# Expert weights of a two-block model: two up tiles in one 2 MB transfer

**Profiler page.** The page is one execution under the profiler, slowest core; times in us unless marked ns, Lnnn a source line. Parts: engine busy times, 40 slices in busy tenths (PEclk is TensorE's granted clock), DMA queues, the critical chain, the costliest instruction groups (busy, mean ns, idle before and its releaser), DMA issues. The chain is left out here.

```text
span 2173.9 us, 38831 instructions
## 1 busy us (share of the span) xinstructions
PE 2070.3 (95%) x15492; PEld 1737.7 (80%) x15492; DVE 1270.5 (58%) x2412; ACT 946.6 (44%) x1724; POOL 124.9 (6%) x115
## 2 busy tenths in 40 slices
PE   8999999999999999998999899998999999999997
PEld 7988888998978988888999888888556765568553
DVE  5465667565667776778665775777114931178211
ACT  5545544545554453446443544444014630065111
POOL 0100000010000024021000005012000000000000
PEclk9999999999999999999999999999999999999999
DMA  6443334444337444346554444339999999999997
GB/s 198 151 136 101 98 98 140 145 144 136 113 123 163 142 152 131 106 137 219 172 191 137 138 147 145 107 118 346 392 421 420 421 413 420 420 421 407 409 420 310
DMA packets 257818, 489.49 MB, mean 225 GB/s; under 512 B 35256, under 2 KB 208216, under 8 KB 223720
## 3 DMA queue, kind: packets, MB, share of 16 engines
q1 hardware_dynamic: 252112, 484.39, 61.6%
q0 software_dynamic: 656, 1.80, 0.2%
q10 hardware_dynamic: 4872, 0.81, 0.2%
HBM read 485.91 MB, written 1.05 MB: 224 GB/s over the span
## 5 line engine op out<-in xcount | busy, mean ns | idle before, releaser
L1356 PE MATMUL bank<-memr 128*128 128x256 f32 (+3 forms) x7056 | 896.6, 286 | 28.4 <-DVE memr L2417 9.7
L1356 PEld LDWEIGHTS bank<-memr 128*128 128x128 f32 (+2 forms) x7056 | 855.5, 185 | 58.8 <-issue 16.3
L2417 DVE TENSOR_TENSOR memr<-mem_low,memr 128x1024 fp32r<-128x1024 f32 (+3 forms) x328 | 400.0, 1238 | 63.8 <-ACT memr L1864 63.1
L1864 ACT CAST memr<-mem_low 128x1024 fp32r<-128x1024 f32 (+3 forms) x328 | 333.3, 1032 | 112.7 <-PE bank L1356 109.8
L1252 DVE SCALAR_TENSOR_TENSOR mem_high<-mem_high,bank 128x128 f32<-128x128 f32 (+1 forms) x88 | 28.0, 318 | 273.4 <-ACT mem_high L1053 273.4
L1053 ACT ACTIVATE mem_high<-bank 128x128 f32<-128x128 f32 (+1 forms) x88 | 26.7, 304 | 348.1 <-PE bank L869 322.8
L869 PE MATMUL bank<-mem_tail,mem_low 128*64 128x256 f32 x1088 | 127.5, 387 | 2.9 <-DMA mem_tail<-in_moe 2.3
L869 PEld LDWEIGHTS bank<-mem_tail,mem_low 128*64 128x64 f32 x1088 | 77.9, 139 | 54.2 <-issue 17.3
L660 PE MATMUL bank<-memr 128*128 128x256 f32 x960 | 115.6, 281 | 3.1 <-DVE memr L2436 3.1
L869 PE MATMUL bank<-mem_ring,mem_low 128*64 128x256 f32 x992 | 113.7, 381 | 3.7 <-DMA mem_ring<-in_moe 3.7
L660 PEld LDWEIGHTS bank<-memr 128*128 128x128 f32 x960 | 114.3, 189 | 3.5 <-issue 3.5
(11 more groups left out here) (367 smaller groups left out, 2815.6 us busy)
## 6 DMA issues: line engine op xcount, KB each, us to landing
mem_tail<-in_moe SPq DMA_DIRECT2D x132, 1024.0 KB, 15.4
mem_ring<-in_moe SPq DMA_DIRECT2D x128, 1024.0 KB, 16.2
mem_low<-in_w_in SPq DMA_DIRECT2D x112, 1024.0 KB, 5.2
mem_tail<-in_ffn_w SPq DMA_DIRECT2D x18, 1024.0 KB, 8.6
mem_low<-in_w_out SPq DMA_DIRECT2D x16, 1024.0 KB, 5.3
mem_low<-in_w_branch SPq DMA_DIRECT2D x12, 1024.0 KB, 5.0
mem_high<-in_ffn_w SPq DMA_DIRECT2D x12, 1024.0 KB, 8.1
mem_low<-in_w_branch SPq DMA_DIRECT2D x16, 512.0 KB, 3.5
```

Of the source, the lines that this page charges most:

```text
L1356: ins = pe.matmul(out(bank), lhsT, rhs, start=((k, i) == order[0] and not half), stop=((k, i) == order[-1]), skip_group_check=half is not ...
L1864: cp(high, raw).then_inc(*sig("w_high", i))
L2417: st(V.tensor_tensor(low, raw, high, ALU.subtract), sig("w_split", i))
```

**Old kernel.**

- time, median of 3: 2174.63 us (2174.55 to 2176.81)
- profiled execution: 2175.69 us, span 2173.9 us
- TensorE (PE) busy: 2070.3 us, 95%
- VectorE (DVE), ScalarE (ACT) busy: 1270.5 us, 946.6 us
- HBM read: 485.91 MB
- expert tiles issued: 132 + 128 to two parts of the ring, 1024 KB each, median 15.4 and 16.2 us from issue to landing

**Task.**

```python
def swiglu(h, w1, w3, w2):
    return (jax.nn.silu(h @ w1) * (h @ w3)) @ w2

def moe_ffn(h, router_w, w1, w3, w2):
    logits = (h @ router_w).astype(jnp.float32)
    top_vals, top_idx = lax.top_k(logits, TOP_K)
    top_w = jax.nn.softmax(top_vals, axis=-1)
    gate = jnp.sum(jax.nn.one_hot(top_idx, N_EXPERTS, dtype=jnp.float32) * top_w[..., None], axis=-2)
    out = jnp.zeros_like(h)
    for e in range(N_EXPERTS):
        out = out + gate[..., e:e + 1].astype(h.dtype) * swiglu(h, w1[e], w3[e], w2[e])
    return out
```

**Change tried.** The host lays the two up tiles of a group side by side, so that a partition's row is 16 KB, and one transfer of 2 MB brings both. The ring's 12 MB become four places for pairs and four for down tiles. The four extra places take pairs 4 and 5 once (the second of them as two transfers of 1 MB), and these are issued after down tile 3. A later pair waits until TensorE is done with both tiles of the pair that had its place; a down tile waits for the down tile four groups earlier. The computation is the same.

```diff
-RAW = 12
+PAIRS = 4
+RAW = 3 * PAIRS
...
+LOAD_ORDER = [n for n in range(TILES) if TILE_ORDER[n][1] != 1]
+LOAD_ORDER.sort(key=lambda n: (FIRST if PAIRS <= TILE_ORDER[n][0] < PAIRS + HI // 2 and TILE_ORDER[n][1] == 0 else n, n))
...
-        def slot_of(n):
-
-            return n if n < FIRST else (n - FIRST) % RAW
+        def pair_of(g):
+
+            return g if g < PAIRS + HI // 2 else (g - PAIRS - HI // 2) % PAIRS
+
+        def raw_tile(n, singles=single, pairs=pair, rest=(wide_hi[:, 0:4096], last_raw)):
+
+            g, j = TILE_ORDER[n]
+            if j == 2:
+                return singles[g % PAIRS]
+            k = pair_of(g)
+            if k > PAIRS:
+                return rest[1][j]
+            return (rest[0] if k == PAIRS else pairs[k])[:, 2048 * j:2048 * (j + 1)]
...
         def moe_sync(sp):
 
+            def weights(expert, i, c, j):
+
+                lo, f = (0, 4096) if j < 2 else (P * 4096, 2048)
+                if i == 0:
+                    return a["moe"][0, c, lo:lo + P * f].rearrange("(p f) -> p f", f=f)
+                return a["moe"][bass.DynSlice(expert[i], 1), c, lo:lo + P * f].rearrange("o (p f) -> (o p) f", f=f)
+
             def body(p, learn):
                 expert = {0: 0}
-                for n in range(TILES):
+                for n in LOAD_ORDER:
...
-                    if n < FIRST:
-                        sp.wait_ge(family("m_done"), p * (TILES + FIRST) + n + 1)
+                    k = pair_of(g)
+                    if j == 2 and g >= PAIRS:
+                        sp.wait_ge(*tile_done(p, down_tile(g - PAIRS)))
+                    elif j < 2 and g >= PAIRS + HI // 2:
+                        sp.wait_ge(*tile_done(p, up_tile(max(q for q in range(g) if pair_of(q) == k), 1)))
                     else:
-                        sp.wait_ge(*tile_done(p, n - (FIRST if n < FIRST + RAW else RAW)))
-                    src = a["moe"][bass.DynSlice(expert[i], 1), c, j].rearrange("o p f -> (o p) f") if i else a["moe"][0, c, j]
-                    sp.dma_start(raw[slot_of(n)], src).then_inc(raw_loaded(p, n)[0], 16)
+                        sp.wait_ge(family("m_done"), p * (TILES + FIRST) + (FIRST if j < 2 and k >= PAIRS else RAW))
+                    if j == 2:
+                        sp.dma_start(single[g % PAIRS], weights(expert, i, c, 2)).then_inc(raw_loaded(p, n)[0], 16)
+                    elif k > PAIRS:
+                        for half in range(2):
+                            sp.dma_start(last_raw[half], weights(expert, i, c, 0)[:, 2048 * half:2048 * (half + 1)])\
+                                .then_inc(raw_loaded(p, n)[0], 16)
+                    else:
+                        sp.dma_start(wide_hi[:, 0:4096] if k == PAIRS else pair[k], weights(expert, i, c, 0))\
+                            .then_inc(raw_loaded(p, n)[0], 16)
```

More of the change, by code:

```diff
@@ L315, in build @@
         top[0] = upper
-        raw, raw_r = map(list, zip(*[carve_both(2048) for _ in range(6)]))
+        pair, pair_r = map(list, zip(*[carve_both(4096) for _ in range(3)]))
         top[0] = mark
-        for i in range(5):
-            raw.append(mem_ring[:, 2048 * i:2048 * (i + 1)])
-            raw_r.append(carve_both(2048)[1])
+        pair.append(mem_ring[:, 0:4096])
+        pair_r.append(carve_both(4096)[1])
+        single, single_r = [], []
+        for i in range(2, 5):
+            single.append(mem_ring[:, 2048 * i:2048 * (i + 1)])
+            single_r.append(carve_both(2048)[1])
         htok = [carve(D)]
@@ L323, in build @@
         top[0] = -(-(after_z + ccols["decay"][0] - c_first) // 8) * 8
-        raw.append(mem_ring[:, top[0] - at_ring:top[0] - at_ring + 2048])
-        raw_r.append(carve_both(2048)[1])
+        single.append(mem_ring[:, top[0] - at_ring:top[0] - at_ring + 2048])
+        single_r.append(carve_both(2048)[1])
         assert top[0] <= after_z + c_all - c_first
         top[0] = 0
-        assert len(raw_r) == RAW
-        raw_hi, hi_r = map(list, zip(*[carve_both(2048) for _ in range(3)]))
-        raw += raw_hi
+        assert len(pair_r) == len(single_r) == PAIRS
+        wide_hi, wide_hi_r = carve_both(6144)
+        hi_r = [wide_hi_r[:, 2048 * i:2048 * (i + 1)] for i in range(3)]
         hi_f = [v.bitcast(F32) for v in hi_r]
@@ L333, in build @@
         hi_r.append(memr_squares[:, 0:2048])
-        raw.append(sq.rearrange("p a b -> p (a b)")[:, 0:2048])
+        last_raw = wide_hi[:, 4096:6144], sq.rearrange("p a b -> p (a b)")[:, 0:2048]
         assert len(hi_r) == HI
@@ L758, in heavy_before, with raw_tile_r @@
             return sum(heavy(k) for k in range(i))
-        def slot_of(n):
-            return n if n < FIRST else (n - FIRST) % RAW
-        def raw_loaded(p, n):
[L766 to L772, removed]
+        def pair_of(g):
[8 more added lines that the diff above has]
+            return (rest[0] if k == PAIRS else pairs[k])[:, 2048 * j:2048 * (j + 1)]
+        def raw_tile_r(n):
+            return raw_tile(n, single_r, pair_r)
+        def raw_loaded(p, n):
+            g, j = TILE_ORDER[n]
+            if j == 2:
+                return family(f"m_down{g % PAIRS}"), 16 * (p * UPS // PAIRS + g // PAIRS + 1)
+            k = pair_of(g)
+            if k >= PAIRS:
+                last = max(range(k - PAIRS, len(chunks), NSLOT))
+                s, before = at(f"w_loaded{k - PAIRS}", last)
+                return s, before + 16 * (k - PAIRS + 1) * (p + 1)
+            of_place = [q for q in range(UPS) if pair_of(q) == k]
+            return family(f"m_up{k}"), 16 * (p * len(of_place) + of_place.index(g) + 1)
         def split_done(p, n):
@@ L857, in up @@
                         pe.wait_ge(*split_done(p, n))
-                        high, low = hi_r[SPLIT.index(n) % HI], raw_r[slot_of(n)]
+                        high, low = hi_r[SPLIT.index(n) % HI], raw_tile_r(n)
                         for k in range(4):
@@ L869, in up @@
                                 ins = pe.matmul(ACC[g % 2][64 * f:64 * f + 64, 0:2 * P], he[i % 2][:, kk, :],
-                                                raw[slot_of(n)][:, 512 * k + 256 * f:512 * k + 256 * (f + 1)],
+                                                raw_tile(n)[:, 512 * k + 256 * f:512 * k + 256 * (f + 1)],
                                                 start=(kk == 0), stop=(kk == KT - 1), skip_group_check=True)
@@ L903, in down @@
                             ins = pe.matmul(SB[0][64 * half:64 * half + 64, :], act_t[:, d % 2, GROUP * f:GROUP * (f + 1)],
-                                            raw[slot_of(n)][:, f * D + 512 * half:f * D + 512 * half + 512],
+                                            raw_tile(n)[:, f * D + 512 * half:f * D + 512 * half + 512],
                                             start=(c == 0 and f == 0), stop=(c == HALF - 1 and f == 1),
@@ L988, in body @@
                         expert[i] = sp.value_load(by_rank[0:1, r:r + 1], min_val=0, max_val=EXPERTS - 1)
-                    if n < FIRST:
-                        sp.wait_ge(family("m_done"), p * (TILES + FIRST) + n + 1)
-                    else:
-                        sp.wait_ge(*tile_done(p, n - (FIRST if n < FIRST + RAW else RAW)))
-                    src = a["moe"][bass.DynSlice(expert[i], 1), c, j].rearrange("o p f -> (o p) f") if i else a["moe"][0, c, j]
-                    sp.dma_start(raw[slot_of(n)], src).then_inc(raw_loaded(p, n)[0], 16)
+                    k = pair_of(g)
+                    if j == 2 and g >= PAIRS:
+                        sp.wait_ge(*tile_done(p, down_tile(g - PAIRS)))
+                    elif j < 2 and g >= PAIRS + HI // 2:
+                        sp.wait_ge(*tile_done(p, up_tile(max(q for q in range(g) if pair_of(q) == k), 1)))
+                    else:
+                        sp.wait_ge(family("m_done"), p * (TILES + FIRST) + (FIRST if j < 2 and k >= PAIRS else RAW))
+                    if j == 2:
+                        sp.dma_start(single[g % PAIRS], weights(expert, i, c, 2)).then_inc(raw_loaded(p, n)[0], 16)
[6 more added lines that the diff above has]
+                            .then_inc(raw_loaded(p, n)[0], 16)
                     if n == 2 * TILES // EXPERTS:
@@ L1019, in high @@
                 act.wait_ge(*tile_done(p, SPLIT[at_ - HI] if at_ >= HI else FIRST - 1))
-                cp(hi_r[at_ % HI], raw[slot_of(n)]).then_inc(family("m_high"), 1)
+                cp(hi_r[at_ % HI], raw_tile(n)).then_inc(family("m_high"), 1)
             def expert_in(p, i):
@@ L1199, in low @@
                 dve.wait_ge(family("m_high"), p * len(SPLIT) + at_ + 1)
-                TTn(raw_r[slot_of(n)], raw[slot_of(n)], hi_f[at_ % HI], ALU.subtract).then_inc(family("m_split"), 1)
+                TTn(raw_tile_r(n), raw_tile(n), hi_f[at_ % HI], ALU.subtract).then_inc(family("m_split"), 1)
             def expert_in(p, i):
@@ L3080 @@
     w1, w3, w2 = (arrays.pop(f"moe_w{i}_2")[0] for i in (1, 3, 2))
-    moe = np.empty((EXPERTS, HALF, 3, P, 2048), np.float32)
```

(7 more changed lines are left out.)

**Effect.** The kernel now needs 0.56% more time.

The change made the kernel slower: 2187.94 us (median of 6 runs, 2183.71 to 2189.38) against 2175.05 us, a ratio of 1.0056 with a 95% interval of 1.0045 to 1.0067, so 12.9 us more. The profiled execution took 2187.15 us, its span is 2185.3 us.

The account below looks back on a forecast made before the run. The prediction took the kernel to be bound by the expert-weight loads between about 1530 and 2160 us, with TensorE only following. Rows -8, start +7 and heavy experts +5 gave +4 us, 2179 us; range 2168 to 2187.

Parts of the forecast that it names:

- the likeliest case: Whole kernel: a little slower, 2179 us; chances 0.23 faster, 0.27 within 0.2%, 0.50 slower.
- the two places of the loss and the gain: Losses at the start (+7 us) and in the two heavy experts (+5 us); gain from 11,264 fewer packets (-8 us).
- the price of the heavy experts: Two heavy experts, TensorE slower than the loads: pairs released and used only whole, about one 2.5 us tile each, +5 us.
- the faster queue's gain: Of 10 us saved by fewer packets, some 2 fall where the ring, not the queue, sets the pace.
- The gain of the rows: Expert weight loads: 16 KB rows mean 11,264 fewer packets at 15 ns, 10 us saved by estimate.
- The fast end of the range: Whole kernel: 2168 us, if the queue nears 436 GB/s and the heavy experts lose nothing more.
- its own condition: 16 KB rows bring the queue near 436 GB/s and the heavy experts lose nothing more.
- the 7 us for the start: First reloads: queue dry for about 10 us in all instead of 3, +7 us.
- The start: First reloads: pair 6 and down tile 4 wait, so the queue runs dry twice, +7 us.
- The prediction's other wait there: At the start, pair 6 waits for both tiles of group 0, near 1530.7 us; part of the +7 us.

**Why the prediction was wrong in size.**

The main cause of the measured +12.9 us (2187.94 us against 2175.05): the queue of weight loads, which sets the pace of the expert stage, runs dry for longer. By the rates in the trace it loses 13.2 us more in the two heavy experts, where TensorE is slower than the loads and every place of the ring is taken, because a 2 MB pair is released and used only as a whole. It loses 6.2 us more at the start, because the first reloaded down tile waits at the head of the queue and the first reloaded pair waits for both tiles of the old one. Against that, the longer rows save 6.5 us. With each half of the pair issued and used by itself (two 1 MB transfers, the rest of the change kept) the loss in the heavy experts was 3.8 us, before 4.2, and the kernel took 2180.19 us; with the first issues reordered in addition it took 2176.53 us, against 2174.74 us before.

- Slower was the likeliest case, and the two places of the loss and the gain were the ones found. But the sum predicted was +4 us, 2179 us, and 2187.94 us lies just above the range of 2168 to 2187.
- The step that failed is the price of the heavy experts, "about one 2.5 us tile for each, +5 us", to which came 2 us of the faster queue's gain that would be lost there: 7 us in all. Measured: 13.2 us. The prediction named the two delays, of release (a place comes free only with the pair's second tile) and of landing (a pair is used only when all 2 MB are there), but charged one tile for both. They nearly add up: with 1 MB transfers, each half used when it had landed saved 3.0 us in each heavy expert, each half issued when its own tile was done 2.4 and 2.8 us, both together 4.8 and 6.2 us. With both delays and 1 MB transfers the heavy experts lost 10.7 us more than before; the 2.5 us that the 2 MB transfers lost beyond that are near the 2 us counted for the faster queue.
- Each delay by itself is near the 2.5 us of a tile, and landing is a little more. At the end of a heavy expert TensorE gathers the next expert's tokens (3.52 us, before the change too) ahead of the next pair; with release by pairs no load was issued there for 9.15 us, with both halves on their own for 6.35. At the start of the first heavy expert TensorE had to wait 4.81 us for the first pair instead of 1.78, and its granted clock was then 0.54 for 5 us, mostly at the lower of its two levels (1.2 GHz), where it had been 1.00 before. The prediction did not have the clock; it belongs to the price of landing, and no run shows how much of the time it costs.
- The gain of the rows was sized too high: 10 us from packets of 15 ns, an estimate fitted to packet times of two stretches of the trace. Where the queue is full it rose from 420.7 to 424.9 GB/s, worth 6.5 us over the 276.8 million bytes. The Trainium skill, "DMA: Bandwidth & Descriptors", section "Rules for kernel authors", asks for 128 partitions and at least 1 MiB for each DMA to get the most bandwidth; the transfers met that already at 1 MB, and the trace agrees: twice the size gave 1.0%. The same page of the Trainium skill, section "Where 436 GB/s comes from", puts the ceiling at 435.2 GB/s; both rates are below it here.
- The fast end of the range does not follow from its own condition. At 436 GB/s, a rate that no run held over the stage, the weights would have taken 23 us less than at 420.7, and with the 7 us for the start the sum would be near 2159 us; the 2168 us given belong to about 430 GB/s. Both are estimates from the bytes and the rate measured before.
- The start was right: a queue that runs dry twice, +7 us predicted, 6.2 measured. The down tile that waits at the head of the queue was issued 0.03 us after the tile that it waits for was done. The prediction's other wait there, that the first reloaded pair needs both tiles of group 0, counts only once the first is gone: with release by halves alone the stretch of 1520 to 1560 us moved 320 GB/s, as with release by pairs; with the order alone put right the loss at the start fell from 10.0 to 7.0 us; with both it was 4.6, before 3.8.
- A rival that the prediction did not name, that the long transfers themselves slow the queue or TensorE, fell: two 1 MB transfers with the same waits took 2190.53 us, no less than the 2 MB ones.

What stays open: with 16 KB rows the waits can't be taken apart, since one row holds both halves, so the shares of landing and release are those of 8 KB rows. For landing alone and release alone (2188.06 and 2186.63 us against 2190.53) the intervals of the times overlap; the shares rest on the rates in one trace of each kernel, and only the two together are clear in the time.

**What to carry to other kernels.**

When a queue of loads sets the pace, price a larger transfer by what it does to the ring: list the longest stretch in which no place comes free, other work of the consumer included, and compare it with the bytes still queued at its start. Here nothing was issued for 9.15 us, and the loads still queued lasted about 6. Landing and release both get coarser, and their delays add. In a queue that waits in order, sort the issues by the time at which their places come free, above all where the first loads have more places than the later ones.

**What had not been expected.**

Rows of 16 KB instead of 8 KB raised the full queue's rate by 1.0% only, 420.7 to 424.9 GB/s, and part of that was lost where TensorE frees the places: in the two heavy experts the queue of 2 MB transfers lost 17.4 us, the same waits with 1 MB transfers 14.9 us. And the longer wait for a pair went together with a lower clock of TensorE: after 4.81 us without work it was granted 0.54 of full speed in the next 5 us, in the kernel before, after 1.78 us, 1.00.
